# A fifth pair of layer 2's conditioning units moved from TensorE's matmuls in the second attention to GpSimd and ScalarE in the first MLP

### What does this kernel compute?

```python
cond = jax.nn.silu(c)
for l in range(DEPTH):                                   # DEPTH = 2
    mod = cond @ w_ada[l] + b_ada[l]                     # 24 units of 256 columns per layer
    sh1, sc1, g1, sh2, sc2, g2 = [m[:, None, :] for m in jnp.split(mod, 6, axis=-1)]
    h = _rms_norm(x, norm1_gain[l]) * (1.0 + sc1) + sh1
    proj = h @ w_in[l]
    ...                                                  # four groups of attention heads -> o
    x = x + g1 * (o @ w_out[l])
    h = _rms_norm(x, norm2_gain[l]) * (1.0 + sc2) + sh2
    x = x + g2 * _conv_glu_ffn(h, w_ffn_up[l], ffn_conv_w[l], ffn_conv_b[l], w_ffn_down[l])
```

### What does the change do?

The number of layer-2 units that are summed outside PE's matmuls goes from 8 to 10. The first MLP takes a pair in steps 0, 2, 4, 6 and 8 instead of 2, 4, 6 and 8. The two pairs around layer 2's first norm become units 10 to 13 instead of 8 to 11, and the second attention keeps three pairs (14 to 19) instead of four; the place that falls away is the one around the second half of unit 7. The host lays out two more units in the summed order. PE makes one pair of 64 matmuls less, with its `take_mod` on DVE, and eight narrow matmuls more.

```diff
-PAIR_FROM = [SETUP_ADA, NA // 2]
+SUMMED = 10
+PAIR_FROM = [SETUP_ADA, SUMMED + 4]
 PAIR_TO = NA - 4

-GAP_PAIRS = {1: [(0, PAIR_TO), (0, PAIR_TO + 2)], 2: [(1, SETUP_ADA), (1, SETUP_ADA + 2)],
+GAP_PAIRS = {1: [(0, PAIR_TO), (0, PAIR_TO + 2)], 2: [(1, SUMMED), (1, SUMMED + 2)],
              3: [(1, PAIR_TO), (1, PAIR_TO + 2)]}
-MLP_STEPS = [(2, 4, 6, 8), ()]
+MLP_STEPS = [(0, 2, 4, 6, 8), ()]
 LAG = 2
...
     s.append(("split_lo", 9))
-    pair()
+    if l == 0:
+        pair()
     mix()
     choice()
     second_half(7)
-    pair_turn()
+    if l == 0:
+        pair_turn()
     s.append(("split_hi", 10))
...
-                wait_mod(NA * (l + 1) + (SETUP_ADA if l + 1 < DEPTH else 0))
+                wait_mod(NA * (l + 1) + (SUMMED if l + 1 < DEPTH else 0))
...
-    units[1, 0:SETUP_ADA] = summed[0:SETUP_ADA]
+    units[1, 0:SUMMED] = summed[0:SUMMED]
```

### What did one profiled run look like?

One profiled execution on the slowest core, in us unless ns is written; L12 is line 12 of the kernel. 1 busy time (PEld: TensorE's weight loads), 2 busy tenths in 40 slices (PEclk: granted clock), 3 DMA queues, 4 the chain that ended last, 5 costly groups with the idle time before them and its releaser, 6 DMA issues.

```text
span 706.4 us, 14484 instructions
## 1 busy us (share of the span) xinstructions
PE 688.7 (98%) x5960; PEld 631.0 (89%) x5960; DVE 514.8 (73%) x944; ACT 407.0 (58%) x674; POOL 122.4 (17%) x95
## 2 busy tenths in 40 slices
PE   8999999999999999999999999999999999999995
PEld 7797898899999999999999888879988888888893
DVE  0565897657888888787767579883689777877776
ACT  2377665734646565646455685673577566655652
POOL 2011013013054535363010010310400000000001
PEclk9999999999999999999999999999999999999998
DMA  8989995655585858587754765656527676555511
GB/s 350 377 249 295 420 383 214 223 196 180 169 308 180 296 182 298 181 296 264 290 177 153 265 252 199 220 199 240 179 74 241 152 259 230 179 179 184 187 47 59
DMA packets 76360, 159.37 MB, mean 226 GB/s; under 512 B 4071, under 2 KB 60168, under 8 KB 67592
## 3 DMA queue, kind: packets, MB, share of 16 engines
q1 hardware_dynamic: 76296, 158.46, 63.8%
HBM read 156.81 MB, written 1.64 MB: 224 GB/s over the span
## 4 chain that ended last, share of the span: by engine, by line
PE 85%; DVE 8%; ACT 3%; DMA 2%; issue 1%; POOL 0%; SPq 0%; POOLq 0%; DVEq 0%
PE bank L981 19%; PE bank L982 18%; PE bank L983 18%; PE bank L1353 11%; PE bank L1355 5%; PE bank L994 4%; DVE w_lo L1748 2%; DMA direct<-in_w_ada 2%; ACT work L1621 1%; PE bank L1027 1%; DVE score L1938 1%; PE bank L1294 1%; PE bank L1137 1%; DVE top L1937 1%; PE bank L1242 1%
## 5 line engine op out<-in xcount | busy, mean ns | idle before, releaser
L1748 DVE TENSOR_TENSOR w_lo<-raw,w_hi 128x2048 fp32r<-128x2048 f32 (+2 forms) x95 | 233.2, 2455 | 68.3 <-ACT w_hi L1467 68.0
L1467 ACT ACTIVATE w_hi<-raw 128x2048 fp32r<-128x2048 f32 (+2 forms) x95 | 179.1, 1887 | 99.7 <-PE bank L983 88.3
L981 PE MATMUL bank<-act_both,w_hi 128*128 128x256 f32 x720 | 206.2, 286 | 0.0
L982 PE MATMUL bank<-act_both,w_hi 128*128 128x256 f32 x720 | 203.7, 283 | 0.0
L983 PE MATMUL bank<-act_both,w_lo 128*128 128x256 f32 x720 | 203.6, 283 | 0.0
L981 PEld LDWEIGHTS bank<-act_both,w_hi 128*128 128x128 f32 x720 | 138.0, 192 | 2.7 <-issue 2.3
L982 PEld LDWEIGHTS bank<-act_both,w_hi 128*128 128x128 f32 x720 | 138.1, 192 | 0.1
L983 PEld LDWEIGHTS bank<-act_both,w_lo 128*128 128x128 f32 x720 | 138.0, 192 | 0.0
L1353 PE MATMUL bank<-act_both,w_hi 128*128 128x512 f32 x320 | 114.0, 400 | 0.0
L1355 PE MATMUL bank<-act_both,w_lo 128*128 128x256 f32 x320 | 89.9, 281 | 0.0
L1353 PEld LDWEIGHTS bank<-act_both,w_hi 128*128 128x128 f32 x320 | 60.1, 188 | 14.8 <-issue 0.2
(11 more groups left out here) (206 smaller groups left out, 1118.1 us busy)
## 6 DMA issues: line engine op xcount, KB each, us to landing
direct<-in_w_ada SPq DMA_DIRECT2D x48, 1024.0 KB, 9.0
raw<-in_w_ffn_up SPq DMA_DIRECT2D x44, 1024.0 KB, 5.1
raw<-in_w_ffn_down SPq DMA_DIRECT2D x22, 1024.0 KB, 4.9
raw<-in_w_in SPq DMA_DIRECT2D x19, 1024.0 KB, 5.3
raw<-in_w_out SPq DMA_DIRECT2D x8, 1024.0 KB, 5.4
raw<-in_w_in SPq DMA_DIRECT2D x2, 984.0 KB, 11.5
bias<-toeplitz SPq DMA_DIRECT2D x4, 384.0 KB, 11.8
xT<-in_x SPq DMA_DIRECT2D x1, 1024.0 KB, 4.9
```

Of the source, the lines that this page charges most:

```text
L981: pe.matmul(dst, lh, rh, start=first, stop=False, skip_group_check=check)
L982: pe.matmul(dst, lh, rl, start=False, stop=False, skip_group_check=check)
L1467: nc.scalar.activation(w_hi[n % RAW][:, 0:cols], raw[n % RAW][:, 0:cols], ACT.Copy).then_inc(hi_done, 1)
L1748: nc.vector.tensor_tensor(w_lo[n % RAW][:, s], raw[n % RAW][:, s], w_hi[n % RAW][:, s].bitcast(F32), ALU.subtract).then_inc(lo_done, 1)
```

### How long did it take before?

| what | value |
|---|---|
| time, median of 3 (lowest to highest) | 712.32 us (709.55 to 712.62) |
| the profiled execution, its span | 708.24 us, 706.4 us |
| PE busy, weight loads busy | 688.7 us (98%), 631.0 us (89%) |
| DVE, ACT, POOL busy | 514.8 us (73%), 407.0 us (58%), 122.4 us (17%) |
| chain that ended last, by engine | PE 85%, DVE 8%, ACT 3%, DMA 2%, issue 1% |
| granted PE clock | 0.997 of full speed |

### What happened to the run time?

Change in run time: +0.7%.

| | before | after |
|---|---|---|
| time, median of 20 runs (lowest to highest) | 709.84 us (708.64 to 716.2) | 715.01 us (713.17 to 719.85) |
| span of the profiled execution | 706.4 us | 713.4 us |
| PE busy; POOL busy | 688.7 us; 122.4 us | 687.4 us; 139.2 us |

The changed kernel is slower: the ratio is 1.007, with a 95% interval of 1.0055 to 1.0086, or 5.0 us of 709.84.

The account below looks back on a forecast made before the run. The prediction took the second attention's stretch to be bound by DVE's chain of waits and the first MLP by PE. It summed 712.3 - 0.5 + 0.8 + 1.1 = 713.7 us, between 710.0 and 717.5 us.

Parts of the forecast that it names:

- main term: First MLP, step 0: POOL's work on the added pair delays DVE's low half, so the taps and PE go about 1.1 us later.
- Only DVE's turn is saved in the second attention, 0.5 us, not PE's 1.95 us: Second attention: the chain of waits runs over DVE, PE's pair lies beside it; about 0.5 us saved, up to 2 us otherwise.
- Eight narrow matmuls in the MLP, 0.8 us, all paid: First MLP, bound by PE: the added pair's eight narrow matmuls take 0.79 us of the chain, all paid, +0.8 us.
- GpSimd's work from about 173 us stretches the low half of weights that started at 177.76 us, and TensorE goes 1.1 us later: First MLP, step 0: the low half takes 4.65 us, ending at 182.4 us; DVE's taps and PE follow about 1.1 us later.
- the strongest rival: First MLP, step 0, from the experiments: ScalarE's 3.3 us of scaling ahead of a high half makes PE wait; no chance given.
- The strongest way to a slower end: First MLP, steps 0 to 2: PE waits for two low halves' excess, 2.36 + 1.09 us, twice, giving about 719.5 us.

### Why was the prediction right in its time and too small in its main term?

The main cause: the added pair's multiplication and additions on GpSimd fell on the start of the first MLP, where VectorE makes the low halves of the activations one by one and TensorE waits for each. Three of these took 3.48, 2.21 and 1.11 us instead of 0.48 us. With GpSimd's multiplication and wide additions on that pair cut to 8 columns, and all else of the change left in, the MLP was 4.07 us shorter, and the kernel 0.7 us slower than before (ratio 1.001, 0.9992 to 1.0028) instead of 5.0 us (1.007, 1.0055 to 1.0086).

The prediction was 713.7 us, 1.4 us over the time before that it started from, 712.3 us, and no change that matters. The measured time of 715.0 us lies in its range, from 710.0 to 717.5 us. That is in part luck: the 712.3 us were a median of three runs, before is 709.8 us over 20 runs, and the loss is 5.0 us and not 1.4. The outcome, slower by over 0.5%, had been given a chance of 0.20, and a time within 0.5% one of 0.72. The idea that GpSimd's work would hold up VectorE at the start of the MLP and through it TensorE was right; the place and with it the size were not. The steps, with a stage measured from the one small operation that TensorE makes in each norm to the same one in the next norm:

- **Only DVE's turn is saved in the second attention, 0.5 us, not PE's 1.95 us: right.** The second attention became 0.53 us shorter. With one pair's matmuls put back there on TensorE, without VectorE's transposition and addition, it stayed at 137.73 us against 137.69 us. With twice as many it grew by 1.61 us, so TensorE has room there for about one pair.
- **Eight narrow matmuls in the MLP, 0.8 us, all paid: borne out, though not tried by itself.** They take 0.79 us of the chain, as such a pair did before, and TensorE has no wait around them that would hide it. With GpSimd's work cut, the MLP was 1.51 us longer than before; with ScalarE's 0.44 us taken off, 1.07 us are left, in which the 0.79 us have room.
- **GpSimd's work from about 173 us stretches the low half of weights that started at 177.76 us, and TensorE goes 1.1 us later: the step that failed, by its place.** The term of 1.1 us measured 4.07 us. GpSimd began at 173.69 us, on the axis of a profile that runs 1.97 us late, so about 171.7 us on the axis of before. Up to 176.4 us there VectorE is at the low halves of the activations. Even a start at 173 us falls among them, and they were not counted as work that GpSimd can hold up, though each stands directly between VectorE and TensorE. The price for the place that the prediction had in mind was right: with GpSimd held until the activations were done, that low half of weights took 4.54 us, TensorE waited 0.98 us for VectorE's convolution taps behind it, and the MLP was 1.07 us longer than with GpSimd's work cut.
- **ScalarE's scaling had no term in the sum.** With seven of its eight scalings left out the MLP was 0.44 us shorter. It was the strongest rival, 3.3 us of work ahead of a high half of weights, but TensorE waited only 0.4 us behind it.
- **The strongest way to a slower end, 719.5 us by two stretched low halves in each unit, didn't come.** Later low halves of weights were stretched as far (3.38 us at 209.96 us, 5.00 us at 215.12 us, against 2.29 us), and TensorE has no wait after 204.17 us in that MLP. What counted here is whether TensorE is ahead, and not how long GpSimd works.

By the runs: -0.53 + 0.79 + 4.07 + 0.44 = 4.8 us of the 5.05 us between the two profiles; the other 0.3 us are not placed.

The operations that were held up have one thing in common, which the traces show: the low halves of the activations and of the weights read two operands from the on-chip buffers `work` or `raw` and `act_both` or `w_hi`. The scaling between them reads one of its operands from a `bank` of the accumulators and kept 0.47 us through all of it. The Trainium skill, page "SBUF — State Buffer", section "Who interferes with whom", says that a VectorE instruction with two inputs from SBUF contends with a GpSimd instruction that reads SBUF, and calls the ports that the two share an exclusive lock. The trace agrees. Each of the three low halves started after a GpSimd operation had started, and ended 0.28 or 0.29 us after that one's end: at 177.60, 180.12 and 181.55 us, behind the multiplication's end at 177.32 us and those of the two additions at 179.83 and 181.26 us. No run took one of the two inputs out of SBUF, so that the shared port is the cause is argued from these times and not shown by an experiment.

### What carries over to other kernels?

Before work is given to an idle engine, look at when its data will arrive and list the operations of its neighbours at that moment; here the work on an engine that was idle on average cost most where a chain passed from one engine to the next with nothing in hand. The same GpSimd work cost 4.07 us at the start of the MLP, about 1 us when it started 4.8 us later in the step, and the like of it no wait at all in later steps, where the weights were split ahead of TensorE. A wait that moves the work must also leave it time before its reader: held until 199.88 us, it was waited for at the other end, 1.4 us by TensorE, and the kernel was 2.5 us slower than before.

### What did the runs show of the hardware that was not expected?

- TensorE's granted clock fell where it stood idle shortly and then made little: with GpSimd held until late, TensorE waited 1.4 us, made eight narrow matmuls, went on with full ones at its full clock from 222.33 us, and between 224 and 226 us ran at 0.50 of full speed, which is the lower of its two levels (1.2 of 2.4 GHz). By 228 us it was back. Matmuls there followed each other every 0.214 us instead of 0.12 us, and fifteen of them gave about 1.4 us away. Waits of 1.36 and 1.40 us in the changed kernel's first step, with full matmuls behind them, show a clock of 1.00 throughout; whether the narrow matmuls or something else made the difference was not tried, and it is one profile.
- The time to the first norm of the first MLP, in code that is the same in all these kernels, lay between 169.25 and 171.50 us in seven profiles of changed kernels (and at 168.76 us in the one of before). A difference of 2 us between the ends of two profiles is thus no evidence here; between fixed points inside them the second attention repeated to within 0.1 us in five profiles with the same pairs (137.66 to 137.73 us).
